# Delta-rule matrices of a hybrid decoder as stacked 64-column blocks

## The diff under test

The zero corners are dropped. A block now has 64 columns, with one chunk on partitions 0 to 63 and its neighbour on partitions 64 to 127; each 128 x 128 product becomes two products of 64 x 64 on opposite corners of the array. ScalarE, VectorE and GpSimd then handle 256 columns where they handled 512. `mx` and `my` of one half lie side by side, so that `xt` and `ty` become one unit `xy`, evicted by one instruction. The unit `w` becomes two units, one per chunk of a pair, and the units `oa0` and `oa1` are by chunk of a pair as well. The masks are stacked once by four ScalarE copies in the first layer, since the constants come in the old layout.

```diff
-LEVEL_UNITS = [()] + [("xt", "ty")] * (LEVELS - 2) + [("ty",)]
+LEVEL_UNITS = [()] + [("xy",)] * (LEVELS - 2) + [("ty",)]
...
-        + [("u", "act"), ("w", "act"),
+        + [("u", "act"), ("w0", "act"), ("w1", "act"),
...
         def mats(i):
-            return big[:, i * 8 * P:(i + 1) * 8 * P].rearrange("p (h t j c) -> p h t j c", h=2, t=2, j=2)
-
-        dec, attn, low, my, mx, mt = (mats(i) for i in range(6))
+
+            return big[:, i * 8 * P:i * 8 * P + 4 * P].rearrange("p (h t j c) -> p h t j c", h=2, t=2, j=2)
+
+        dec, attn, low, mt = (mats(i) for i in (0, 1, 2, 5))
+        mxy = big[:, 24 * P:32 * P].rearrange("p (h c) -> p h c", h=2)
+        mx, my = (big[:, 24 * P:32 * P].rearrange("p (h n t j c) -> p h n t j c", h=2, n=2, t=2, j=2)[:, :, n] for n in range(2))
+        chunks = [slice(0, 64), slice(64, P)]
...
+        def of_chunk(ap, n):
+
+            return ap.rearrange("p k (j n c) -> p k j n c", j=2, n=2)[:, :, :, n, :]
+
+        def of_chunk_bank(unit):
+            return side.bank(unit)[:, 0:256].rearrange("p (k j c) -> p k j c", k=2, j=2)
...
                 for t in range(2):
                     h = 2 * t + hp
-                    last = mm(ps[:, t * SEQ:(t + 1) * SEQ], ident[row:row + 32, row + h:row + h + 1].to_broadcast([32, P]), rows[row:row + 32], start=True, stop=True)
+                    for n, r in enumerate(chunks):
+                        last = mm(halves(ps[r, t * P:(t + 1) * P]), ident[row:row + 32, row + h:row + h + 1].to_broadcast([32, 64]),
+                                  rows[row:row + 32].rearrange("p (j n c) -> p j n c", j=2, n=2)[:, :, n, :], start=True, stop=True)
...
                     for j in range(2):
-                        c = slice(j * P, (j + 1) * P)
-                        o = (t * 2 + j) * P
-                        last = mm(ps[:, o:o + P], qkv[r, 2 + t, c], qkv[r, q0 + t, c], start=True, stop=True)
+                        o = (t * 2 + j) * 64
+                        for n, out in enumerate(chunks):
+                            c = slice(j * P + 64 * n, j * P + 64 * n + 64)
+                            last = mm(ps[out, o:o + 64], qkv[r, 2 + t, c], qkv[r, q0 + t, c], start=True, stop=True)
...
                     if lv > 1:
-                        pe.wait_ge(S("side_dve"), side.taken(f"xt{hp}_{lv - 1}"))
+                        pe.wait_ge(S("side_dve"), side.taken(f"xy{hp}_{lv - 1}"))
                     ps = side_bank(f"t{hp}_{lv}")
                     for i in range(4):
                         t, j = i // 2, i % 2
-                        if lv == 0:
-                            last = nc.tensor.transpose(ps[:, i * P:(i + 1) * P], my[:, hp, t, j, :], ident)
-                        else:
-                            last = mm(ps[:, i * P:(i + 1) * P], lowc[:, hp, t, j, :], mx[:, hp, t, j, :], start=True, stop=True)
+                        for r in chunks:
+                            a, b = (my[r, hp, t, j, :], ident[r, r]) if lv == 0 else (lowc[r, hp, t, j, :], mx[r, hp, t, j, :])
+                            last = mm(ps[r, i * 64:(i + 1) * 64], a, b, start=True, stop=True)
                     last.then_inc(S("side"), 1)
                     half(f"g{4 + lv}", hp)
                     if lv:
                         pe.wait_ge(S("side_act"), side.taken(f"t{hp}_{lv}"))
-                    if lv > 1:
-                        pe.wait_ge(S("side_dve"), side.taken(f"ty{hp}_{lv - 1}"))
                     for n in LEVEL_UNITS[lv]:
                         ps = side_bank(f"{n}{hp}_{lv}")
-                        for i in range(4):
-                            t, j = i // 2, i % 2
-                            a, b = (my, mt) if n == "xt" else (mt, my)
-                            last = mm(ps[:, i * P:(i + 1) * P], a[:, hp, t, j, :], b[:, hp, t, j, :], start=True, stop=True)
+                        for o, a, b in ((0, my, mt), (256, mt, my)) if n == "xy" else ((256, mt, my),):
+                            for i in range(4):
+                                t, j = i // 2, i % 2
+                                for r in chunks:
+                                    last = mm(ps[r, o + i * 64:o + (i + 1) * 64], a[r, hp, t, j, :], b[r, hp, t, j, :], start=True, stop=True)
                         last.then_inc(S("side"), 1)
...
-            for j in range(2):
-                ps = side_bank(f"oa{j}")
-                for h in range(NH):
-                    t, q = h // 2, 64 * (h % 2)
-                    last = mm(ps[q:q + 64, t * P:(t + 1) * P], uu[:, j, h * DH:(h + 1) * DH], attn[:, h % 2, t, j, :], start=True, stop=True)
+            for n, r in enumerate(chunks):
+                ps = side_bank(f"oa{n}")
+                for i in range(4):
+                    t, j = i // 2, i % 2
+                    for hp in range(2):
+                        h = 2 * t + hp
+                        last = mm(ps[64 * hp:64 * hp + 64, i * 64:(i + 1) * 64], uu[r, j, h * DH:(h + 1) * DH], attn[r, hp, t, j, :], start=True, stop=True)
                 last.then_inc(S("side"), 1)
...
+            def stack_masks():
+
+                act.wait_ge(once["tables_load"], 16)
+                A(lev[64:P, :, 0:64], lev[64:P, :, 64:P], ACT.Copy).then_inc(once["masks"], 1)
+                A(incl[64:P], chunk_ident[64:P], ACT.Copy).then_inc(once["masks"], 1)
+                act.wait_ge(once["masks"], 2)
+                A(chunk_ident[0:64], ident[0:64, 0:64], ACT.Copy).then_inc(once["masks"], 1)
+                A(chunk_ident[64:P], ident[64:P, 64:P], ACT.Copy).then_inc(once["masks"], 1)
...
                     act.wait_ge(S("side"), side.ready(f"t{hp}_{lv}"))
-                    A(flat(mt if lv else mx)[:, hp, :], side.bank(f"t{hp}_{lv}")[:], ACT.Identity).then_inc(S("side_act"), 1)
+                    A(flat(mt if lv else mx)[:, hp, :], side.bank(f"t{hp}_{lv}")[:, 0:256], ACT.Identity).then_inc(S("side_act"), 1)
...
                     tt(lowc[:, hp].rearrange("p t j c -> p (t j) c"), low[:, hp].rearrange("p t j c -> p (t j) c"),
-                       over(cst_("lev", lv * P, (lv + 1) * P), 4), ALU.mult).then_inc(S("lowc"), 1)
+                       over(lev[:, lv, 0:64], 4), ALU.mult).then_inc(S("lowc"), 1)
...
                     for n in LEVEL_UNITS[lv]:
-                        m = mx if n == "xt" else my
+                        c = slice(0 if n == "xy" else 256, 512)
                         unit = f"{n}{hp}_{lv}"
                         dve.wait_ge(S("side"), side.ready(unit))
-                        V.tensor_tensor(flat(m)[:, hp, :], flat(m)[:, hp, :], side.bank(unit)[:], ALU.subtract).then_inc(S("side_dve"), 1)
+                        V.tensor_tensor(mxy[:, hp, c], mxy[:, hp, c], side.bank(unit)[:, c], ALU.subtract).then_inc(S("side_dve"), 1)
```

More of the change, by code:

```diff
@@ L276, in trunk @@
         ropec, ropes = two("ropec", 1)[:, 0, :], two("ropes", 1)[:, 0, :]
-        mx_sq = mx.rearrange("p h t j c -> p (h t j c)").rearrange("p (k t) -> p k t", k=4)
+        mx_sq = big[:, 32 * P:40 * P].rearrange("p (k t) -> p k t", k=4)
         turns_a, turns_b = flat8, ret
@@ L291, in trunk @@
         once = {n: nc.alloc_semaphore(n) for n in (
-            "small_loads", "x_load", "tables_load", "pre_dve", "remainders",
+            "small_loads", "masks", "x_load", "tables_load", "pre_dve", "remainders",
             "squares_in", "squares_added", "sums_in", "rms_in", "inv_in", "pre_act", "pre_pool", "fin_dve", "fin_pe", "stored",
@@ L324, in trunk @@
         ident, bo = cst_("ident"), cst_("bo")
+        lev = cst_("lev").rearrange("p (l c) -> p l c", l=LEVELS)
+        incl, chunk_ident = cst_("incl")[:, 0:64], cst_("incl")[:, 64:P]
         sm = {}
@@ L751, in tensor_layer @@
                     o = j * 256 + h * DH
-                    last = mm(ps[:, o:o + DH], my[:, hp, t, j, :], vb[:, j, h * DH:(h + 1) * DH], start=True, stop=True)
+                    for r in chunks:
+                        last = mm(ps[r, o:o + DH], my[r, hp, t, j, :], vb[r, j, h * DH:(h + 1) * DH], start=True, stop=True)
             last.then_inc(S("side"), 1)
-            ps = side_bank("w")
-            for h in range(NH):
-                t, hp = h // 2, h % 2
-                for j in range(2):
-                    o = t * SEQ + j * P
-                    last = mm(ps[64 * hp:64 * hp + 64, o:o + P], kbe[:, j, h * DH:(h + 1) * DH], my[:, hp, t, j, :], start=True, stop=True)
-            last.then_inc(S("side"), 1)
+            for n, r in enumerate(chunks):
+                ps = side_bank(f"w{n}")
+                for i in range(4):
+                    t, j = i // 2, i % 2
+                    for hp in range(2):
+                        h = 2 * t + hp
+                        last = mm(ps[64 * hp:64 * hp + 64, i * 64:(i + 1) * 64], kbe[r, j, h * DH:(h + 1) * DH], my[r, hp, t, j, :], start=True, stop=True)
+                last.then_inc(S("side"), 1)
             def state_up(n):
@@ L776, in from_state @@
                 pe.wait_ge(S("side_dve"), side.taken(f"su{n - 1}"))
```

(35 more changed lines are left out.)

## What the kernel has to compute

```python
def gated_deltanet(qkv, z, beta_logit, a_logit, conv_w, a_log, dt_bias, norm_w):
    ...
    q, k, v = to_chunks(q, c), to_chunks(k, c), to_chunks(v, c)      # c = 64, four chunks
    beta = to_chunks(beta[..., None], c)[..., 0]
    gc = jnp.cumsum(to_chunks(g[..., None], c)[..., 0], axis=-1)
    diff = gc[..., :, None] - gc[..., None, :]
    decay = jnp.where(incl, jnp.exp(jnp.where(incl, diff, 0.0)), 0.0)
    kk = jnp.einsum("bhncd,bhnmd->bhncm", k, k)
    lower = jnp.where(strict, beta[..., None] * kk * decay, 0.0)
    rhs = jnp.concatenate([v * beta[..., None], k * (beta * jnp.exp(gc))[..., None]], axis=-1)
    sol = lax.linalg.triangular_solve(lower, rhs, left_side=True, lower=True, unit_diagonal=True)
    u, w = sol[..., :dv], sol[..., dv:]
    attn = jnp.einsum("bhncd,bhnmd->bhncm", q, k) * decay
    ...
    # then four steps, one per chunk:
    #   v_new = u_n - w_n @ state;  o = q_n @ state + attn_n @ v_new
    #   state = state * dec_n + k_n^T @ v_new
```

## Baseline

| | before |
|---|---|
| median of 3 runs | 1387.17 us (1385.26 to 1389.63) |
| profiled execution, its own time | 1387.45 us |
| its span in the trace | 1385.7 us |
| TensorE matmul busy | 1339.0 us (97%) |
| TensorE weight load busy | 1306.5 us (94%) |
| VectorE busy | 919.4 us (66%) |
| ScalarE busy | 651.9 us (47%) |
| GpSimd busy | 259.8 us (19%) |
| granted TensorE clock, mean | 0.989 |

### Profiler output for the unedited kernel

How to read it: one execution, slowest core, us unless ns; L and a number is a source line. 1 busy time by engine, 2 the same in 40 slices (tenths; PEclk the granted TensorE clock), 3 DMA queues, 4 the chain that set the end, 5 groups by cost and what they waited for, 6 DMA issues and landing times.

```text
span 1385.7 us, 26198 instructions
## 1 busy us (share of the span) xinstructions
PE 1339.0 (97%) x11102; PEld 1306.5 (94%) x11102; DVE 919.4 (66%) x1359; ACT 651.9 (47%) x942; POOL 259.8 (19%) x199
## 2 busy tenths in 40 slices
PE   6999999999999999999999999999899999999998
PEld 6999999988898999999999999999888999999997
DVE  6777546876976865555477765577678677655553
ACT  6444547633234454444454455476322354544442
POOL 2000011005742720000110000200168254100000
PEclk9999999989999999999999999999999999999999
DMA  6555554533232545556555556454322335455553
GB/s 228 192 183 188 191 189 148 182 98 114 64 108 76 183 142 192 187 193 216 185 164 185 183 186 198 150 182 151 116 84 78 106 117 174 154 189 192 190 178 118
DMA packets 61316, 220.17 MB, mean 159 GB/s; under 512 B 6928, under 2 KB 7184, under 8 KB 60688
## 3 DMA queue, kind: packets, MB, share of 16 engines
q1 hardware_dynamic: 61200, 218.50, 49.0%
HBM read 217.42 MB, written 1.05 MB: 158 GB/s over the span
## 4 chain that ended last, share of the span: by engine, by line
PE 79%; DVE 15%; ACT 3%; DMA 1%; issue 1%; SPq 0%; DVEq 0%; ACTq 0%
PE bank L479 24%; PE bank L480 23%; PE bank L481 23%; DVE wlo L1235 4%; PE bank L728 2%; ACT whi L890 1%; DMA raw<-weights 1%; PE bank L499 1%; DVE qkv L1450 1%; DVE bank L1573 1%; PE bank L716 1%; DVE tmpA L1572 1%; PE bank L657 1%; DVE flat L1255 1%; PE bank L668 1%
## 5 line engine op out<-in xcount | busy, mean ns | idle before, releaser
L479 PE MATMUL bank<-xh,whi 128*128 128x256 f32 x2384 | 677.3, 284 | 5.7 <-DVE wlo L1235 4.5
L480 PE MATMUL bank<-xl,whi 128*128 128x256 f32 x2384 | 669.5, 281 | 0.0
L481 PE MATMUL bank<-xh,wlo 128*128 128x256 f32 x2384 | 668.3, 280 | 0.0
L1235 DVE TENSOR_TENSOR wlo<-raw,whi 128x1024 fp32r<-128x1024 f32 (+1 forms) x382 | 475.1, 1273 | 158.6 <-ACT whi L890 157.0
L890 ACT ACTIVATE whi<-raw 128x1024 fp32r<-128x1024 f32 (+1 forms) x414 | 417.0, 1035 | 106.7 <-DMA raw<-weights 89.2
L479 PEld LDWEIGHTS bank<-xh,whi 128*128 128x128 f32 x2384 | 451.9, 190 | 13.7 <-issue 8.1
L480 PEld LDWEIGHTS bank<-xl,whi 128*128 128x128 f32 x2384 | 452.0, 190 | 0.2
L481 PEld LDWEIGHTS bank<-xh,wlo 128*128 128x128 f32 x2384 | 451.7, 189 | 0.0
L479 PE MATMUL bank<-hh,whi 128*128 128x256 f32 x704 | 197.3, 280 | 0.0
L480 PE MATMUL bank<-hl,whi 128*128 128x256 f32 x704 | 196.8, 280 | 0.0
L481 PE MATMUL bank<-hh,wlo 128*128 128x256 f32 x704 | 196.5, 279 | 0.0
(11 more groups left out here) (347 smaller groups left out, 1357.3 us busy)
## 6 DMA issues: line engine op xcount, KB each, us to landing
raw<-weights SPq DMA_DIRECT2D x350, 512.0 KB, 3.9
raw<-weights SPq DMA_DIRECT2D x64, 448.0 KB, 3.9
cst<-consts SPq DMA_DIRECT2D x1, 1088.0 KB, 11.8
par<-params SPq DMA_DIRECT2D x1, 1072.5 KB, 8.2
par<-params SPq DMA_DIRECT2D x1, 1060.5 KB, 9.7
x<-x_in SPq DMA_DIRECT2D x1, 1024.0 KB, 5.6
y_out<-ret SPq DMA_DIRECT2D x4, 256.0 KB, 2.2
ropec<-positions SPq DMA_DIRECT2D x1, 128.0 KB, 2.1
```

The lines of the kernel that those rows point to most:

```text
L479: mm(out, w[0], a[0], start=start, stop=False)
L480: mm(out, w[0], a[1], start=False, stop=False)
L481: return mm(out, w[1], a[0], start=False, stop=stop)
L1235: V.tensor_tensor(slot(wlo, i), slot(raw, i), r32(slot(whi, i)), ALU.subtract).then_inc(S("low_dve"), 1)
```

## On the chip

New time over old: 0.9848, so faster.

The kernel after takes 1364.43 us (median of 4 runs, 1363.27 to 1367.37) against 1388.4 us for the kernel before in the same comparison: a ratio of 0.9848, 95% interval 0.9826 to 0.987. The medians lie 24 us apart; by the ratio and its interval the kernel is 18 to 24 us faster.

A forecast was written before the change was run, and what follows sets the result against it. The prediction took TensorE, busy 97% of the span, as the bound. Its terms summed to 13 + 3 + 5 + 1 = 22 us less, giving 1365 us, range 1352 to 1378.

The forecast's parts named there:

- The level products: Delta rule's small products in each layer's mixer: 45 ns per narrow instruction, 60.0 us become about 47, a gain of 13 us.
- The waits: TensorE's waits for the S5 scan, 10.9 us: y product runs ahead, faster t and xy products lengthen them; net 3 us less.
- The row broadcasts: Row-broadcast products on TensorE, 11.8 us: become 64 instructions of 64 columns, 4.1 us at 64 ns; counted as 5 us gained.
- The products of q and k against k: Products against k on TensorE: another 1 us gained.
- The rivals: Set up with the experiments, without chances: the merged unit, or the shorter evictions, carries the gain.
- The feared price of jumping between opposite corners: Strongest way to slower: each jump drains the array, 8 jumps in each of 60 units add 48 us, about 1425 us.
- The 0.1 us that was read as lost: On TensorE before the change, the next product after the narrow form lost about 0.1 us; basis for the 48 us.

## Review

### Why the total was right and its terms were not

**The main cause.** The kernel is bound by TensorE (97% busy), and the change takes 20.7 us of busy time from it, as against 20.1 us of span; idle time stays at 47 us. What makes the small products cheap is that the two 64 by 64 products of a pair stand on opposite corners of the array and run side by side: they start 7 ns apart, and over a unit it is 34 ns from one instruction to the next. With only the order changed, so that the products of one corner follow each other, it is 57 ns, twice of which is the 114 ns of a 128 by 128 instruction before; the kernel then took 1376.19 us instead of 1364.43. The trace agrees with what the Trainium skill says in "TensorEngine Tiling (Array Packing)", Key Properties: tiles work independently and can load weights and multiply in parallel.

**The level products: right in direction, mis-sized.** The forecast put a narrow instruction at 45 ns and the gain at 13 us. Measured was 34 ns. The busy time of these products went from 60.0 to 34.9 us; counted from start to start, which leaves out ends that overlap with the next product, it went from 52.3 to 32.5 us, so 19.8 us less.

**The waits: this step failed.** The forecast let the S5 waits shrink by 3 us net. The wait for the scan did shrink by 3.7 us (10.9 to 7.2 us), but a wait of 3.0 us for GpSimd came up, so the booked waits fell by 0.7 us only. And the S5 output products (those on the scanned and rotated S5 values, at the end of levels 1 to 4), which had run in pairs on two column groups, now found their second operand late in levels 2 to 4: the eight of a level took 2.2 us in levels 2 and 3 and 3.3 us in level 4, instead of 0.99 and 1.4 us. Most of that stands in the busy time and not in a wait row: without idle time, these products went from 8.7 to 14.2 us. So the S5 chain on VectorE and GpSimd cost TensorE about 5 us more than before, not 3 us less. The end of level 2 in the first layer shows how, counted from the start of level 1: TensorE reaches these products after 27.1 us instead of 29.2 us, while GpSimd has their second operand ready after 28.3 us instead of 28.5 us. With the S5 rotations and scans cut to a quarter in both kernels, these products took 8.0 us in both, the change was worth 15.1 us in levels 1 to 4 instead of 8.9 us, and 29.7 us in all instead of 24.0.

**The row broadcasts: right in size.** For the products that spread a row of numbers over the partitions 5 us were forecast; they went from 11.8 to 6.1 us. About 1 us of it is the clock: before, one unit took 2.07 us in a stretch at the low clock, where another of its stage took 1.12 us. The forecast had them as instructions of 64 columns at 64 ns; in the trace they have 64 weight columns but stream 128, and eight of them take 0.58 us, 73 ns each.

**What was too small or missing in the sum.** The products of q and k against k gave 3.3 us, not 1. The units `u` and `w` gave 2.2 us and stood in no term. Level 0 cost 1.3 us: in the trace a transpose of 128 columns is one instruction, while the narrow product with the unit matrix that replaces a part of it is two, so that a unit went from 4 instructions and 0.38 us to 16 and 0.61 us.

**A stretch at the low clock went away.** In the first layer of the kernel before, the stage of the scores took 20.71 us at a mean granted clock of 0.84, while in the second layer it took 17.59 us at 1.00: 3.1 us. In the kernel after the stage is at 1.00 in both layers (14.94 and 14.90 us). Other stretches at the lower level (1.2 of 2.4 GHz) came in its place elsewhere, for instance in the first layer's levels 1 to 4, 0.97 instead of 1.00; the mean over the whole span is 0.989 in both kernels, so the clock explains next to nothing of the 20 us of span.

**The rivals.** With the updates of x and y in two units per level again the kernel took 1369.33 us; with evictions and masks of the old width at the levels, 1367.74 us. Each is a few us, and neither is the main cause. The feared price of jumping between opposite corners, 48 us in all, isn't there: alternating is the faster order, 34 ns against 57. The 0.1 us that was read as lost by the dense product behind a narrow unit is no price of the narrow form either: the first dense instruction behind a narrow unit is followed by the next after 0.22 us, behind a 128 by 128 unit after 0.21 us, against the usual 0.12 us. What does cost something is going into the narrow form: the last dense instruction before a narrow unit was followed after 0.20 us, where before the change a 128 by 128 unit followed after 0.11 us. With some 22 such places that is about 2 us, an estimate. The Trainium skill, "TensorEngine Tiling (Array Packing)", Key Properties, says that changing the tiling mode drains the engine, and not a change of tile alone; the 0.20 us and the 34 ns fit that.

So the total, 1365 us forecast and 1364.43 us measured, was met by luck: errors cancelled. The level products, the products against k and `u` and `w` gave about 25 us where 14 stood in the sum. Against that the S5 chain took about 5 us where 3 were to be won, going into the narrow form took about 2 us, and level 0 took 1 us. With the 6 us of the row broadcasts these figures come to some 23 us. The 3 us between them and the 20.1 us of span were not traced to a cause in full; a longer wait ahead of the row broadcasts (7.8 us instead of 6.6 us) is a part of them.

### What to carry to other kernels

Blocks with zero corners are worth splitting when the two halves can stand on opposite corners and alternate; here the same products in runs of 8 or 16 on one corner saved TensorE next to nothing. Before counting such a saving, follow the chain of the other engines that runs beside it: where it is nearly as long as TensorE's work, shorten it first, or it takes a part of the gain. Look also at products that ran side by side only because both operands were early: when one comes late, the time is lost although the engine looks busy.

### What was not expected of the hardware

Two 64 by 64 instructions on the same corner, 57 ns each, cost exactly what one 128 by 128 instruction did (114 ns), and alternating corners brought them to 34 ns. An order that is sorted only in part overlaps too. The four S5 output instructions on `tmpE` stand ahead of the four on `tmpF` in the program, yet in the kernel before they started in pairs 10 ns apart. With the products sorted by corner, the second corner's first instruction started while three of the first corner's were still to start, but no sooner. And a late operand cost these pairs just its lateness: 0.99 us for the eight with both operands there, 1.38 us with the second 0.40 us late, 2.19 us with it 1.21 us late.
